# Loading the first input in eight single blocks, the first in two transfers, and the GLA query weights in halves

## The edit

The input comes in eight chunks of one block. Chunk 0 comes in two transfers: the tokens with the value and decay weights (528 columns), then the key weights (256 columns). For chunk 0, VectorE makes both words of the tokens (a copy to fp32r and a subtraction), while ScalarE rounds the weights in two parts, one for each transfer; VectorE subtracts those in two parts too. TensorE waits for each part alone. The queries' weights are issued only after chunk 1 has been split, and in two transfers of 512 KB, each with a wait of its own. Chunks 0 and 2 and the first half of `gq` share semaphores with other transfers, whose counts are moved accordingly; `unit` and `low` share one as well.

```diff
-    CHUNKS = [(0, 1), (1, 2), (2, 3), (3, 4), (4, 6), (6, 8)]
+    CHUNKS = [(k, k + 1) for k in range(KC)]
...
+        late_flat = fac_late[:, :, :].rearrange("p l c -> p (l c)")
+        chunk_at = [flat_[:, n * XW:(n + 1) * XW] for flat_ in (x_raw[:, 0], x_raw[:, 1], late_flat, spare) for n in range(2)]
...
+        chunk_loaded = [loaded[c // 2] if c in (0, 2) else sem(f"own_chunk{c}_loaded") for c in range(NC)]
+        keys0_loaded = sem("own_chunk0_keys_loaded")
...
+        def split_at(c):
+
+            return 2 * c + 4
...
-            for c in range(NC):
+            sp.dma_start(chunk_raw(0)[:, :, 0:OWN + VA], ins["first"][:, 0:1, 0:OWN + VA]).then_inc(chunk_loaded[0], 16)
+            sp.dma_start(chunk_raw(0)[:, :, OWN + VA:XW], ins["first"][:, 0:1, OWN + VA:XW]).then_inc(keys0_loaded, 16)
+            for c in range(1, NC):
                 sp.dma_start(chunk_raw(c), ins["first"][:, slice(*CHUNKS[c]), :]).then_inc(chunk_loaded[c], 16)
...
-                    sp.wait_ge(chunk_split, 2 * int(freed_by[-1]) + 2)
+                    sp.wait_ge(chunk_split, split_at(int(freed_by[-1])))
...
-                sp.dma_start(raw_of(name), dram[name]).then_inc(loaded[LANDS[name][0]], 16)
+                if name == "gq":
+                    first_half, second_half = pieces(name)
+                    sp.wait_ge(chunk_split, split_at(1))
+                    sp.dma_start(raw_of(name)[:, first_half], dram[name][:, first_half]).then_inc(chunk_loaded[1], 16)
+                    sp.dma_start(raw_of(name)[:, second_half], dram[name][:, second_half]).then_inc(loaded[LANDS[name][0]], 16)
+                else:
+                    sp.dma_start(raw_of(name), dram[name]).then_inc(loaded[LANDS[name][0]], 16)
...
-            for c in range(NC):
+            raw, hi = wv_chunk(0, wvka[0])
+            act.wait_ge(chunk_loaded[0], 16)
+            nc.scalar.activation(hi[:, :, 0:VA], raw[:, :, 0:VA], ACT.Copy).then_inc(chunk_rounded, 1)
+            act.wait_ge(keys0_loaded, 16)
+            nc.scalar.activation(hi[:, :, VA:VKA], raw[:, :, VA:VKA], ACT.Copy).then_inc(chunk_rounded, 1)
+            for c in range(1, NC):
...
-            for c in range(NC):
+            raw, hi, lo = x_chunk(0, x_hi, x_lo)
+            dve.wait_ge(chunk_loaded[0], 16)
+            nc.vector.tensor_copy(hi, raw).then_inc(chunk_split, 1)
+            dve.wait_ge(chunk_split, 1)
+            nc.vector.tensor_tensor(lo, raw, hi.bitcast(F32), ALU.subtract).then_inc(chunk_split, 1)
+            raw, hi, lo = wv_chunk(0, *wvka)
+            for n, cols in enumerate((slice(0, VA), slice(VA, VKA))):
+                dve.wait_ge(chunk_rounded, n + 1)
+                nc.vector.tensor_tensor(lo[:, :, cols], raw[:, :, cols], hi[:, :, cols].bitcast(F32), ALU.subtract).then_inc(chunk_split, 1)
+            for c in range(1, NC):
...
-                pe.wait_ge(chunk_split, 2 * c + 1)
-                pe.wait_ge(chunk_rounded, 2 * c + 2)
+                pe.wait_ge(chunk_split, split_at(c) - (1 if c else 2))
+                pe.wait_ge(chunk_rounded, 2 * c + 2 if c else 1)
...
-                                pe.wait_ge(chunk_split, 2 * c + 2)
+                                pe.wait_ge(chunk_split, split_at(c) - (0 if c else 1))
...
+                        if k == a == 0:
+                            pe.wait_ge(chunk_rounded, 2)
...
+                            if k == a == 0 and n == 2:
+                                pe.wait_ge(chunk_split, split_at(0))
```

More of the change, by code:

```diff
@@ L110, in project_own @@
         qk = spare[:, NF * W:NF * W + TILES * 2 * W].rearrange("p (s c) -> p s c", s=TILES)
-        chunk_at = [x_raw[:, 0, 0:XW], x_raw[:, 0, XW:2 * XW], x_raw[:, 1, 0:XW], x_raw[:, 1, XW:2 * XW], fac_late[:, :, :].rearrange("p l c -> p (l c)"),
-                    spare]
+        late_flat = fac_late[:, :, :].rearrange("p l c -> p (l c)")
+        chunk_at = [flat_[:, n * XW:(n + 1) * XW] for flat_ in (x_raw[:, 0], x_raw[:, 1], late_flat, spare) for n in range(2)]
         mq_pad = [k[:, 1] for k in (k_both, k_lo)]
@@ L135, in project_own @@
         wide_ps = bank[:, 4:6, :]
-        chunk_loaded = [sem(f"own_chunk{c}_loaded") for c in range(NC)]
         chunk_rounded, chunk_split = sem("chunk_rounded"), sem("chunk_split")
@@ L144, in project_own @@
         made, masks_made = sem("constants_made"), sem("masks_made")
-        dec_padded, padded, att_set, spread_set, unit_set = (sem(n) for n in ("dec_padded", "padded", "att_set", "spread_set", "unit_set"))
+        dec_padded, padded, att_set, spread_set = (sem(n) for n in ("dec_padded", "padded", "att_set", "spread_set"))
+        keys0_loaded = sem("own_chunk0_keys_loaded")
         logit_ready, abs_taken, soft_exp, log_done, la_done, summed = (sem(n) for n in (
@@ L157, in item_loaded @@
             at = LANDS[name][0]
-            return loaded[at], 16 * [n for n in ITEMS if LANDS[n][0] == at].index(name) + 16
+            return loaded[at], 16 * ([n for n in ITEMS if LANDS[n][0] == at].index(name) + 1 + (at < 2))
+        def split_at(c):
+            return 2 * c + 4
         def pieces(name):
@@ L278, in round_item @@
             def round_item(name):
-                act.wait_ge(*item_loaded(name))
+                if name == "gq":
+                    act.wait_ge(chunk_loaded[1], 32)
+                else:
+                    act.wait_ge(*item_loaded(name))
                 if name in READER:
                     act.wait_ge(*unit_ready(READER[name]))
-                for cols in pieces(name):
+                for n, cols in enumerate(pieces(name)):
+                    if name == "gq" and n:
+                        act.wait_ge(*item_loaded(name))
                     nc.scalar.activation(words(name)[0][:, cols], raw_of(name)[:, cols], ACT.Copy).then_inc(rounded, 1)
@@ L306, in turned_decays @@
                 act.wait_ge(ga_turned, 1)
-                act.wait_ge(low_set, 1)
+                act.wait_ge(low_set, 2)
                 nc.scalar.activation(low[0:RANK, :], ga_ps, ACT.Copy).then_inc(low_ready, 1)
@@ L493, in overlay @@
                     ins_.then_inc(overlaid, 1)
-            nc.vector.memset(unit[:, :], 1.0).then_inc(unit_set, 1)
+            nc.vector.memset(unit[:, :], 1.0).then_inc(low_set, 1)
             nc.vector.memset(low[:, :], 1.0).then_inc(low_set, 1)
-            for c in range(NC):
+            raw, hi, lo = x_chunk(0, x_hi, x_lo)
[8 more added lines that the diff above has]
+            for c in range(1, NC):
                 dve.wait_ge(chunk_rounded, 2 * c + 1)
```

## The computation

```python
proj = x @ w_in                       # x: (1, 2048, 1024), w_in: (1024, 3088)
gq, gk, gv, gg, ga, sq, sk, sv, sg, mq, mg = split(proj)
log_a = log_sigmoid(ga @ w_a2 + b_a) / 16
o_gla = rms_norm(gla_chunked(gq, gk, gv, log_a))          # 4 heads, dk 64, dv 128
o_sb  = stick_breaking(sq, sk, sv)                        # 4 heads of 64, causal
o_mem = softmax(mq @ km.T / 8) @ vm                       # km, vm = mem @ w_mem_kv, 256 memory tokens
y = concat(o_gla * silu(gg), o_sb * silu(sg), o_mem * silu(mg)) @ w_out
out = layer_norm(2 ** 0.25 * x + y)
```

## Where the time went without the edit

| | |
|---|---|
| median of 3 runs | 370.27 us (369.99 to 370.34) |
| the profiled execution's own time | 369.91 us |
| its span, slowest core (core 5) | 368.1 us (cores 366.8 to 368.1) |
| TensorE busy | 352.1 us (96%), 2826 matmuls |
| VectorE, ScalarE, GpSimd busy | 281.7 (77%), 211.6 (57%), 63.2 us (17%) |
| mean granted TensorE clock, core 5 and core 0 | 0.991 and 0.996 |
| TensorE's waits up to 80 us, core 5 | 5.8 before its first matmul, 0.8, 0.7, 0.6 (2 of them), 0.3 us |
| a block of `first` | 392 KB |

### One profiled run, no edit

One profiled execution on the slowest core, in us unless ns is written; L12 is line 12 of the kernel. 1 busy time (PEld: TensorE's weight loads), 2 busy tenths in 40 slices (PEclk: granted clock), 3 DMA queues, 4 the chain that ended last, 5 costly groups with the idle time before them and its releaser, 6 DMA issues.

```text
span 368.1 us, 7065 instructions; the slowest of 8 cores (366.8 to 368.1 us)
## 1 busy us (share of the span) xinstructions
PE 352.1 (96%) x2826; PEld 343.8 (93%) x2826; DVE 281.7 (77%) x501; ACT 211.6 (57%) x400; POOL 63.2 (17%) x67
## 2 busy tenths in 40 slices
PE   3899999999999999999999999999999999999991
PEld 3799999989999999999999999999999999998881
DVE  3649999885978668676685767968997888696556
ACT  3557777745555464454644546446588988691322
POOL 8500100013100000000000003607651334100002
PEclk9999999999999999999999999999999999999998
DMA  7986333302030030300303003332369586530002
GB/s 185 318 298 217 120 133 114 116 12 117 4 114 2 2 115 2 114 2 2 115 2 114 3 2 114 116 114 95 137 213 293 192 330 244 216 116 2 0 0 114
DMA packets 6957, 41.55 MB, mean 113 GB/s; under 512 B 892, under 2 KB 1294, under 8 KB 2574
## 3 DMA queue, kind: packets, MB, share of 16 engines
q1 hardware_dynamic: 6350, 40.06, 31.5%
q10 hardware_dynamic: 576, 1.05, 0.7%
HBM read 40.06 MB, written 1.05 MB: 112 GB/s over the span
## 4 chain that ended last, share of the span: by engine, by line
PE 70%; DVE 5%; ACT 2%; issue 1%; DVEq 0%
PE bank L1651 37%; PE bank L1770 10%; PE bank L1836 6%; PE bank L1685 4%; PE bank L1674 3%; PE bank L1665 2%; PE bank L1666 2%; PE bank L1754 2%; PE bank L1794 1%; DVE x_lo L1526 1%; DVE prod L1333 1%; PE bank L1813 1%; ACT wk_hi L1074 1%; PE bank L1816 0%; DVE keep L1392 0%
## 5 line engine op out<-in xcount | busy, mean ns | idle before, releaser
L1651 PE MATMUL bank<-wvka_hi,x_hi 128*128 128x272 f32 (+1 forms) x224 | 65.2, 291 | 0.0
L1651 PE MATMUL bank<-wvka_hi,x_lo 128*128 128x272 f32 (+1 forms) x224 | 64.0, 286 | 0.0
L1651 PE MATMUL bank<-wvka_lo,x_hi 128*128 128x272 f32 (+1 forms) x224 | 63.8, 285 | 0.0
L1353 DVE TENSOR_TENSOR wT_lo<-bank,wT_hi 128x512 fp32r<-128x512 f32 (+1 forms) x32 | 21.5, 673 | 31.8 <-ACT wT_hi L1066 31.6
L1035 ACT ACTIVATE keep<-bank 128x512 f32<-128x512 f32 x28 | 16.8, 599 | 50.2 <-PE bank L1666 50.2
L1651 PEld LDWEIGHTS bank<-wvka_hi,x_lo 128*128 128x128 f32 x224 | 42.3, 189 | 0.0
L1651 PEld LDWEIGHTS bank<-wvka_hi,x_hi 128*128 128x128 f32 x224 | 42.3, 189 | 0.0
L1651 PEld LDWEIGHTS bank<-wvka_lo,x_hi 128*128 128x128 f32 x224 | 42.3, 189 | 0.0
L1066 ACT ACTIVATE wT_hi<-bank 128x512 fp32r<-128x512 f32 (+1 forms) x32 | 18.7, 585 | 35.6 <-PE bank L1674 35.5
L1337 DVE TENSOR_TENSOR_SCAN prod<-keep,carry 128x256 f32<-128x256 f32 x56 | 38.8, 734 | 0.0
L1651 PE MATMUL bank<-x_hi,wk_hi 128*128 128x256 f32 x128 | 36.8, 287 | 0.0
(11 more groups left out here) (318 smaller groups left out, 1110.7 us busy)
## 6 DMA issues: line engine op xcount, KB each, us to landing
x_raw<-in_xT SPq DMA_DIRECT2D x7, 1024.0 KB, 5.5
x_raw<-in_x_pre SPq DMA_DIRECT2D x5, 1024.0 KB, 6.2
x_raw<-in_w_gate SPq DMA_DIRECT2D x4, 1024.0 KB, 5.5
wo_raw<-in_w_out SPq DMA_DIRECT2D x4, 1024.0 KB, 9.8
x_raw<-in_w_gv SPq DMA_DIRECT2D x3, 1024.0 KB, 5.9
x_raw<-in_w_own SPq DMA_DIRECT2D x2, 1024.0 KB, 13.0
x_raw<-in_w_mem SPq DMA_DIRECT2D x2, 1024.0 KB, 6.1
x_own<-in_x_pre SPq DMA_DIRECT2D x2, 1024.0 KB, 6.6
```

What stands on the lines that cost most here:

```text
L1353: nc.vector.tensor_tensor(lo, turned, hi.bitcast(F32), ALU.subtract).then_inc(wt_done, 1)
L1651: last = nc.tensor.matmul(out, a, b, start=start, stop=stop)
```

## A guess before measuring

The prediction took TensorE (busy 96% of the span) as the bound. Gains of 0.2 + 1.5 + 1.7 us, less 0.4 to 0.5 for the next weights, made 2.9 us on the slowest core: 367.4 us, range 366.2 to 369.3.

## Measured

New time over old: 1.0018, so close to no change.

The changed kernel takes 370.4 us (median of 20 runs) against 370.12 us for the kernel before, run beside it: a ratio of 1.0018, 95% interval 1.0009 to 1.0026. On a second chip it took 370.18 against 369.88 us, 1.002 (1.0006 to 1.0034). It is slower by about 0.3 us, where 2.9 us less had been forecast. The spans of the profiled execution are 367.3 to 368.4 us (366.8 to 368.1 before); the slowest core is now core 7. Core by core, the three on which the granted clock had fallen before (3, 5 and 6) changed by -0.3, -0.8 and +0.2 us, and the five others took 0.2 to 1.4 us longer, where 1.6 less had been forecast for such cores.

A forecast was written before the change was run, and what follows sets the result against it.

The forecast's parts named there:

- TensorE waits 0.80 and 0.71 us for the pairs; single blocks remove that: Last four input blocks: TensorE waits for the first pair's leading and trailing words; single blocks remove 1.5 us of waits.
- With the waits the fall of the clock goes, worth 1.7 us: After the pair waits core 5's granted clock falls to 0.52 for 3.5 us; removing the waits should save 1.7 us.
- The first matmul starts 0.3 us earlier, and a part of it is lost in waiting for block 1: Kernel start: the smaller first transfer starts TensorE perhaps 0.3 us earlier, part lost waiting for block 1; 0.2 us counted.
- the strongest way to the other side: Start: extra transfer and issue delay block 1, TensorE stalls about 1 us at 1.2 GHz, about 370.8 us; slower given 0.04.
- The next weights land near 22 us, which takes only 0.4 to 0.5 us of the gain: After the stream: the next weights' split, tied to landing near 22 us, moves only about 3.0 us, costing 0.4 to 0.5.
- The query weights' first half lands by about 17 us, in time: End of stream: first half lands by about 17 us instead of 18.8, before TensorE wants it at 19.6.

## Review

### Why the prediction was wrong

The main cause of the measured outcome, 370.4 us instead of the forecast 367.4, is that two of the transfers land later than before (means over the cores): block 1 of the input at 8.3 us instead of 7.4, and the memory queries' weights (`mq`) at 24.0 us instead of 22.1. Each is enough by itself to take most of the gain. The late block 1 makes TensorE wait 1.6 us in the mean while it still runs at the pace of 1.2 GHz, so that the stream of the first input ends at 21.9 us, hardly sooner than the 22.1 of before; in the profiled run the end of the stream, and not the landing of `mq`, set the first matmul on `mq` on six of the eight cores. The late `mq` is a floor below it: rounding and splitting these weights takes 4.3 us, so TensorE can't use them before some 28.3 us in the mean, and it used them at 29.0 before the change. Whatever the stream gains, all but some 0.7 us has to be waited away here, as on the slowest core. With TensorE kept busy ahead of block 1 and `mq` as it was, the stream ended 0.8 us sooner and the time stayed, 370.12 us against 370.18 for the changed kernel on the same chip. With the first block in one transfer (which cures block 1) and only half of `mq` transferred (which cures the other), the kernel took 368.67 us, and the first matmul on `mq` moved from 28.8 to 27.4 us. `mq` cured alone was not tried; six of the eight cores didn't wait for it.

Point by point:

- **"TensorE waits 0.80 and 0.71 us for the pairs; single blocks remove that": right.** In the trace of after no core waits for the last four blocks; core 5 rounds the fifth at 11.89 us (forecast: landed near 11.7).
- **"With the waits the fall of the clock goes, worth 1.7 us": right where it stood, wrong as a gain.** Before the change three cores (3, 5 and 6) had fallen to 0.57 in the mean for 4 us behind the waits for the pairs; core 5 is granted 1.00 from 16.5 to 20 us now, where it was 0.52. But the fall can follow the new waits too: core 4 was granted 0.57 from 11 to 15 us behind its wait of 2.63 us, and on the second chip the slowest core 0.57 from 28.5 to 32.5 us, at the end of a wait of 2.14 us for `mq` and behind it. And the forecast took no account of the slow stretch at the start becoming longer.
- **"The first matmul starts 0.3 us earlier, and a part of it is lost in waiting for block 1": this step failed.** The start came 0.5 us earlier on core 5 (0.7 in the mean, of which the smaller first transfer brought 0.4), and the wait for block 1 was not a part of that but 1.07 to 2.63 us on seven of eight cores. Block 1 landed at 8.3 us instead of 7.4. With chunk 0 in one transfer again it landed at 7.5 us and the wait fell to a mean of 0.4 us; with the pairs back but the split transfer kept it landed at 8.4. So the extra transfer ahead of block 1 is the cause, and not the size of the later blocks. The wait falls in the stretch in which TensorE still runs at the pace of 1.2 GHz, and lengthens it: on core 5 the full pace came at 13.9 us instead of 9.8. With the wait filled by matmuls it came by 10.9 us on seven of eight cores (at 11.0 to 14.5 us on seven with the wait), so it is the idle time that prolongs it. This was what the prediction named as the strongest way to the other side, with a stall of 1 us and 370.8 us; its chance was put far too low. That its time came out so near is in part luck, as it didn't count on the late `mq`.
- **"The next weights land near 22 us, which takes only 0.4 to 0.5 us of the gain": this step failed, and would have held back the gain even without the other.** The order and the bytes ahead of `mq` are the same, and the forecast left its landing where it was. It landed at 24.0 us. Core 7 shows the step by itself: its stream ended at 19.50 us, 1.95 us sooner than in the trace of before and as forecast, and its first matmul on `mq` was at 28.99 us instead of 28.36, making it the slowest core of the run.
- **Where those 2 us come from.** With the query weights (`gq`) issued as before, whole and early, `mq` landed at 23.4 us; with chunk 0 in one transfer at 23.5; with both undone at 22.4. So both the split first transfer and the change to the query weights delay it, by 1.0 to 1.2 us each alone on top of these 22.4 and by 1.6 together, and the eight blocks by 0.3. The records of the queue's packets, summed up to a moment (means over the cores), show two parts. Up to 22.0 us 5.61 MB had been moved, against 5.82 before, which at some 320 GB/s is an estimated 0.7 us; this part goes with the late, halved query weights (5.61 MB with these alone, 5.75 with the split first transfer alone, 5.79 with neither). The rest is that more of the later transfers' bytes are moved before the last ones of `mq`: at its landing 6.16 MB had been moved, 5.86 before, where the transfers up to it hold 5.34. At the landing of block 1 it is 1.34 to 1.38 MB with the split first transfer and 1.18 to 1.25 without it, where the transfers up to block 1 hold 0.80; what had been moved up to 7.4 us differs by only 0.04 MB (1.15 and 1.19). The Trainium skill, "DMA: Bandwidth & Descriptors", section "Queues, rings and completion order", says that each of the DMA engines over which a transfer is split has a ring of its own. These sums agree with engines that are not in step; which of them lags, and why the split makes it worse, stays open, and so does whether the late issue or the halving of the query weights is what costs, as neither was tried alone.
- **"The query weights' first half lands by about 17 us, in time": right on seven cores**, at 16.8 to 18.4 us; on the eighth it landed at 19.9, and TensorE waited 0.86 us for its words. It is needed: in the kernel with eight blocks, the first in one transfer, and the query weights whole, they landed at 18.8 us and five of eight cores waited 0.67 to 1.77 us for their words.

### What to carry to other kernels

When a stage of transfers at full bandwidth feeds a stage of compute, list every deadline of the stage, not only the waits that the profile shows: here the weights for the product after the next landed at 22.1 us and were rounded from 24.3 (means over the cores), 2.2 us of slack that no wait shows, and the change used it up twice, by being earlier and by delivering them later. Don't split the first transfer of a queue to start a fraction of a microsecond sooner without looking at when the second block lands: the split started TensorE 0.4 us sooner in the mean and was paid with a mean wait of 1.6 us ahead of block 1 (0.4 without it). A gauge such as the start of the first matmul behind the stage, taken on all cores, shows in one trace what the whole time hides in its spread.

### What the runs showed of the hardware

- At the start TensorE runs at the pace of 1.2 GHz (a matmul of 256 columns every 0.21 us, against 0.12 later), and the granted clock in the windows of core 5 reads 1.00 all the while; when the clock falls later in the kernel before, the same column reads 0.52. Only the count of matmuls in a window tells of the first: 18 from 9.6 to 13.6 us on core 5 after, 33 before. The Trainium skill, "TensorE: Matmul & The Clock Gate", section "Part 1: The HAM clock gate (the "warmup" mystery)", says that the default state is the throttled one and that activity releases it; the run with the filled wait agrees, with the full pace by 10.9 us on seven cores instead of 11.0 to 14.5 on seven of the changed kernel on that chip.
- A wait as short as 0.3 to 0.4 us ahead of block 1 can be followed by a late full pace (13.1 and 14.0 us on two cores with chunk 0 in one transfer) or by an early one (9.7 us on another), so its cost varies from core to core by more than the wait itself.
- The granted clock fell to about half for some 4 us at or behind waits of 2.14 us (core 1 of the changed kernel on the second chip) and 1.99 us (core 5 with the filled wait), and did not behind one of 2.13 us (core 7 of the changed kernel): the length of the wait alone doesn't decide it.
- With the first block cut into transfers of 264 and 128 KB the next block landed 0.8 to 0.9 us later in the mean (8.3 us, against 7.5 in one transfer and 7.4 before), although the bytes ahead of it were the same and the cores had moved nearly as much by 7.4 us (1.15 MB, 1.19 before). The traces don't show which engine or packet lags.
